# Hybrid SSD, attention and expert layer: smaller first loads, two single-use weight buffers, a split last projection, and another way to mark the chosen experts

## The edit

- The first four weight slots come from an input laid out on the host as the buffers hold them (`w_lat`); the first slot and the transposed x are loaded in smaller pieces, with the gain `g_mix` in front of x. TensorE's start no longer waits for the constants.
- Two further buffers of 1 MiB (`head`) take expert slots 16 and 17 of the stream. They are used once; all later slots go through the ring of 16, two places earlier. Some small tensors of the front part move into memory that the expert part reuses.
- The last of the four products with `w_o` (tokens 128 to 255, columns 512 to 1023) is made as two products of 256 columns, each with its add, its turn and its part of the logits.
- The chosen experts are marked by replacing the four largest logits (`match_replace`) and comparing with the logits; indices and one-hot rows are made later.
- TensorE's first expert group is unrolled ahead of its loop, which has one more, empty turn at the end.
- The last weight slot is loaded in two halves, each with its own semaphore, and the output is stored in four pieces instead of two.

```diff
@@ -107,8 +108,8 @@
        ("S0 S1 yT0 yT1 yT2 yT3 S2 S3 ssdout0 PT0 PT1 ssdout1 O0 O1 S4 S5 PT2 ssdout2 PT3 PT4 O2 PT5 O3 O4 O5 ssdout3".split())]
     + [("mlaout0", "dve"), ("mlaout2", "dve"), ("mlaout1", "dve"), ("mT0", "act"), ("mT2", "act"), ("mlaout3", "dve"),
        ("wo0", "dve"), ("mT1", "act"), ("mT3", "act"), ("wo1", "dve")]
-    + [("wo2", "dve"), ("x2T0", "act"), ("x2T1", "act"), ("x2T2", "act"),
-       ("logits0", "dve"), ("wo3", "dve"), ("x2T3", "dve"), ("rank0", "dve"), ("logits1", "dve"), ("rank1", "dve")])
+    + [("wo2", "dve"), ("x2T0", "act"), ("x2T1", "act"), ("wo3", "dve"),
+       ("x2T2", "act"), ("logits0", "dve"), ("wo4", "dve"), ("x2T3", "dve"), ("x2T4", "dve"), ("rank0", "dve"), ("logits1", "dve"), ("rank1", "dve")])
 INDEX = {name: n for n, (name, _) in enumerate(PRODUCTS)}
 ORDINAL = {name: sum(e == engine for _, e in PRODUCTS[:n]) for n, (name, engine) in enumerate(PRODUCTS)}
 
...
@@ -390,13 +400,23 @@
         def nth(i, j, last=False):
             return HALF + EJ * i + j - (HALF if last else 0) if i >= 0 else j - 6
 
-        def place(n):
-
-            return (n + RAW) % RING
-
-        def ring_slot(n):
-
-            r = place(n)
+        def in_head(n, first):
+
+            return first and RING <= n < RING + HEAD
+
+        def use(n, first):
+
+            return n if first and n < RING else n - HEAD
+
+        def place(n, first=False):
+
+            return (use(n, first) + RAW) % RING
+
+        def ring_slot(n, first=False):
+
+            if in_head(n, first):
+                return head[:, n - RING, :]
+            r = place(n, first)
             return raw[:, r, :] if r < RAW else raw_more[:, r - RAW, :]
 
...
@@ -442,49 +463,70 @@
                     load_slot(e, n)
 
 
-            for h in range(2):
-                sp_.dma_start(hraw[:, 4 * h:4 * h + 4, :], xT_in[:, 4 * h:4 * h + 4, :]).then_inc(xT_got[h], 16)
-                front_load(h)
-            for t in range(TT):
-                sp_.dma_start(resid[:, t, :], x[P * t:P * t + P, :]).then_inc(x_in[t], 16)
-            for n in range(2, NF - 4):
+            sp_.dma_start(gain_tokens[:, 0:KD + 512], xT_in[:, 0:KD + 512]).then_inc(xT_got[0], 16)
+            sp_.dma_start(raw[:, 0, 0:2 * CA], w_lat[0, :, 0:2 * CA]).then_inc(first_in, 16)
+            sp_.dma_start(gain_tokens[:, KD + 512:KD + 1024], xT_in[:, KD + 512:KD + 1024]).then_inc(xT_got[1], 16)
+            sp_.dma_start(raw[:, 0, 2 * CA:4 * CA], w_lat[0, :, 2 * CA:4 * CA]).then_inc(raw_in[0], 16)
+            sp_.dma_start(gain_tokens[:, KD + 1024:], xT_in[:, KD + 1024:]).then_inc(xT_got[2], 16)
+            for n in range(1, 4):
+                cols = FRONT_SLOTS[n][4]
+                if n == 2:
+                    for t in range(TT):
+                        sp_.dma_start(resid[:, t, :], x[P * t:P * t + P, :]).then_inc(x_in[t], 16)
+                sp_.dma_start(raw[:, n, 0:4 * cols], w_lat[n, :, 0:4 * cols]).then_inc(raw_in[n], 16)
+            for n in range(4, NF - 4):
...
             for n in (NF - 4, NF - 3):
                 front_load(n)
             for n in range(5, RING - RAW):
-                load_slot(0, n)
+                load_slot(0, n, True)
             for n in (NF - 2, NF - 1):
                 front_load(n)
             sp_.wait_ge(filled, INDEX["mlaout3"] + 1)
             for n in (2, 3):
-                load_slot(0, n)
+                load_slot(0, n, True)
             for m in range(NF - RAW, NF):
                 sp_.wait_ge(filled, INDEX[FRONT_SLOTS[m][5]] + 1)
-                load_slot(0, RING - RAW + m % RAW)
+                load_slot(0, RING - RAW + m % RAW, True)
+                if m == NF - RAW + 3:
+                    sp_.wait_ge(filled, INDEX["mT3"] + 1)
+                    load_slot(0, RING, True)
+            load_slot(0, RING + 1, True)
+            for n in range(RING + HEAD, HALF + GE * EJ):
+                sp_.wait_ge(w_free, n - HEAD + 1 if n < 2 * RING + HEAD else n + 1)
+                load_slot(0, n, True)
             sp_.wait_ge(routed, 1)
             runs = sp_.value_load(loadi[0:1, 1:2], min_val=0, max_val=PASSES * EXPERTS)
             with sp_.Fori(0, PASSES) as b:
                 with sp_.If(runs > b * EXPERTS):
-                    with sp_.Fori(0, NG - 1) as g:
-                        rest_of_group(b * NG + g, g * GE)
+                    with sp_.Fori(0, NG - 2) as g:
                         start_of_group(b * NG + g + 1, g * GE + GE)
+                        rest_of_group(b * NG + g + 1, g * GE + GE)
                     G, e, skipped = b * NG + NG - 1, EXPERTS - GE, nth(GE - 1, 6)
+                    start_of_group(G, e)
                     rest_of_group(G, e, range(RING, skipped))
                     with sp_.If(runs > b * EXPERTS + EXPERTS):
                         rest_of_group(G, e, range(skipped, HALF + GE * EJ))
                         start_of_group(b * NG + NG, 0)
+                        rest_of_group(b * NG + NG, 0)
                     with sp_.Else():
                         for j in (10, 11):
                             n = nth(GE - 1, j, last=True)
                             sp_.wait_ge(w_free, G * (GE * EJ) + n + 1)
-                            sp_.dma_start(ring_slot(n), w_down[EXPERTS - 1, j - 8]).then_inc(raw_in[place(n)], 16)
+                            if j == 10:
+                                sp_.dma_start(ring_slot(n), w_down[EXPERTS - 1, j - 8]).then_inc(raw_in[place(n)], 16)
+                            else:
+                                sp_.dma_start(ring_slot(n)[:, 0:D], w_down[EXPERTS - 1, j - 8, :, 0:D]).then_inc(raw_in[place(n)], 16)
+                                sp_.dma_start(ring_slot(n)[:, D:2 * D], w_down[EXPERTS - 1, j - 8, :, D:2 * D]).then_inc(last_in, 16)
             for t in range(TT):
-                sp_.wait_ge(y_added, runs * 4 + 4 + 2 * t + 2)
-                sp_.dma_start(out[P * t:P * t + P, :], resid[:, t, :]).then_inc(stored, 16)
-            sp_.wait_ge(stored, 16 * TT)
+                for s in range(2):
+                    cols = slice(512 * s, 512 * s + 512)
+                    sp_.wait_ge(y_added, runs * 4 + 4 + 2 * t + s + 1)
+                    sp_.dma_start(out[P * t:P * t + P, cols], resid[:, t, cols]).then_inc(stored, 16)
+            sp_.wait_ge(stored, 16 * 2 * TT)
 
 
         @block.gpsimd
...
@@ -818,7 +859,7 @@
             want_sqrt()
             def square_half(t, s):
 
-                act.wait_ge(emptied["dve"], ORDINAL[f"wo{2 * t + s}"] + 1)
+                act.wait_ge(emptied["dve"], ORDINAL[f"wo{2 * t + s + (t and s)}"] + 1)
                 act.activation(x2n[:, t, 512 * s:512 * s + 512], resid[:, t, 512 * s:512 * s + 512], ACT.Square,
                                accum_out=stat[:, 20 + 2 * t + s:21 + 2 * t + s]).then_inc(x2_sq, 1)
 
@@ -907,10 +948,9 @@
                 dve.tensor_scalar(stat[:, b], stat[:, a], 1.0 / n, EPS, ALU.mult, ALU.add).then_inc(done, 1)
 
             dve.memset(stat[:, 58:59], 1.0).then_inc(one, 1)
-            dve.wait_ge(gmix_in, 16)
             for k in range(KD):
-                if k % 4 == 0:
-                    dve.wait_ge(xT_got[k // 4], 16)
+                if k in (0, 2, 4):
+                    dve.wait_ge(xT_got[k // 2], 16)
                 dve.tensor_scalar(hraw[:, k, :], hraw[:, k, :], gmix[:, k:k + 1], None, ALU.mult).then_inc(hraw_done, 1)
             dve.wait_ge(x_sq, TT)
             mean_eps(slice(0, 2), slice(2, 4), D, x_ms)
...
@@ -1178,19 +1219,24 @@
                                          op0=ALU.mult, op1=ALU.add).then_inc(emptied["dve"], 1)
                 dve.wait_ge(emptied["dve"], ORDINAL[f"logits{t}"] + 1)
                 settle(dve.max(out=top[:, t, :], in_=lg[:, t, :]))
+                dve.tensor_copy(topr[:, t, 0:TOPK], top[:, t, 0:TOPK]).then_inc(top_kept, 1)
+                dve.wait_ge(top_kept, t + 1)
+                settle(dve.match_replace(out=rest[:, t, :], in_to_replace=topr[:, t, :], in_values=lg[:, t, :], imm_value=-3.4028235e38))
+                dve.tensor_tensor(pickedb[:, t, :], rest[:, t, :], lg[:, t, :], ALU.not_equal).then_inc(picked_done, 1)
+                dve.tensor_scalar(tg[:, t, 4:5], top[:, t, 0:1], -1.0, None, ALU.mult).then_inc(top_done, 1)
+
+            def experts_of(t):
+
                 settle(dve.max_index(out=topi[:, t, :], in_max=top[:, t, :], in_values=lg[:, t, :]))
                 settle(dve.tensor_copy(topf[:, t, :], topi[:, t, :]))
-                dve.tensor_scalar(tg[:, t, 4:5], top[:, t, 0:1], -1.0, None, ALU.mult).then_inc(top_done, 1)
                 experts = iota_e[:, :].unsqueeze(1).to_broadcast([P, TOPK, EXPERTS])
                 settle(dve.tensor_tensor(onehot[:, t, :, :], experts,
                                          topf[:, t, 0:TOPK].unsqueeze(2).to_broadcast([P, TOPK, EXPERTS]), ALU.is_equal))
-                settle(dve.tensor_reduce(picked[:, t, :], onehot[:, t, :, :].rearrange("p k e -> p e k"), AX.X, ALU.add))
```

(143 more changed lines are left out.)

39 lines of the change are left out of this document (11 added, 28 removed).

## What the kernel has to compute

```python
h = rms_norm(x, g_mix[l])
proj = h @ w_in[l]
...
y_ssd = ssd_branch(z, xbc, dt_raw, ...) @ w_ssd_out[l]
y_mla = mla_branch(q_lat, kv_lat, k_rope, ...) @ w_mla_out[l]
g = jax.nn.sigmoid(gate_logits)
merged = g[..., :d] * y_ssd + g[..., d:] * y_mla
x = x + merged @ w_o[l]
h2 = rms_norm(x, g_ffn[l])
# moe
logits = h2 @ w_router + b_router
top_vals, top_idx = lax.top_k(logits, 4)
gates = jax.nn.softmax(top_vals, axis=-1)
# each of 32 experts, on its tokens
gu = xb @ w_gate_up[e] + b_gate_up[e]            # 1024 x 2048
glu = jnp.minimum(gu[..., :1024], 7.0)
lin = jnp.clip(gu[..., 1024:], -7.0, 7.0)
act = glu * jax.nn.sigmoid(1.702 * glu) * (lin + 1.0)
y = act @ w_down[e] + b_down[e]                  # 1024 x 1024
x = x + gate-weighted sum of the y of each token
```

## The kernel as it stood

| | us |
|---|---|
| median of 3 runs (lowest, highest) | 1247.14 (1246.72, 1247.87) |
| the profiled execution | 1247.06 |
| its span in the profile | 1245.3 |
| TensorE (PE) busy | 1183.6 (95%) |
| VectorE (DVE) busy | 374.1 (30%) |
| ScalarE (ACT) busy | 231.3 (19%) |

### Profiler output for the unedited kernel

How to read it: one execution, slowest core, us unless ns; L and a number is a source line. 1 busy time by engine, 2 the same in 40 slices (tenths; PEclk the granted TensorE clock), 3 DMA queues, 4 the chain that set the end, 5 groups by cost and what they waited for, 6 DMA issues and landing times.

```text
span 1245.3 us, 14345 instructions
## 1 busy us (share of the span) xinstructions
PE 1183.6 (95%) x5057; PEld 465.1 (37%) x5057; DVE 374.1 (30%) x793; ACT 231.3 (19%) x475; POOL 66.5 (5%) x63
## 2 busy tenths in 40 slices
PE   8999999999999999999899899999999999999987
PEld 5665555545433333332232223223322322232222
DVE  1459522311523222232222222222322132213222
ACT  1334242102411211211021012101210210021011
POOL 1057400001100000000000000000000000000000
PEclk9999999999999999999999999999999999999999
DMA  8644313295699999999999999999999999999997
GB/s 309 225 157 183 136 68 136 74 384 217 243 422 426 427 427 427 428 427 428 427 428 427 428 427 429 427 428 428 427 428 427 428 428 427 427 428 427 429 427 297
DMA packets 79066, 448.00 MB, mean 360 GB/s; under 512 B 8928, under 2 KB 11392, under 8 KB 29888
## 3 DMA queue, kind: packets, MB, share of 16 engines
q1 hardware_dynamic: 75856, 444.69, 86.1%
q10 hardware_dynamic: 3184, 2.99, 0.8%
HBM read 446.58 MB, written 1.06 MB: 359 GB/s over the span
## 4 chain that ended last, share of the span: by engine, by line
PE 49%; SPq 30%; DMA 17%; issue 2%; DVE 0%; ACT 0%; DVEq 0%
SPq L428 30%; PE bank L1357 15%; PE bank L1704 13%; DMA raw_more<-in_w_gate_up 12%; PE bank L1726 6%; DMA raw<-in_w_gate_up 4%; PE bank L1387 3%; PE bank L1690 3%; PE bank L1625 2%; PE bank L1749 2%; PE bank L1735 1%; DMA raw<-in_w_in 1%; PE bank L1472 1%; PE bank L1541 0%; PE bank L1566 0%
## 5 line engine op out<-in xcount | busy, mean ns | idle before, releaser
L1704 PE MATMUL bank<-raw_more,x_ 128*64 128x512 f32 x1296 | 307.9, 602 | 19.5 <-DMA raw_more<-in_w_gate_up 16.9
L1357 PE MATMUL bank<-raw,arena 128*128 128x512 f32 (+2 forms) x452 | 190.5, 581 | 3.3 <-DMA raw<-in_w_in 3.3
L1704 PE MATMUL bank<-raw,x_ 128*64 128x512 f32 x752 | 179.9, 603 | 10.3 <-DMA raw<-in_w_gate_up 9.1
L1704 PEld LDWEIGHTS bank<-raw_more,x_ 128*64 128x64 f32 x1296 | 81.4, 136 | 195.6 <-issue 119.5
L1726 PE MATMUL bank<-raw_more,mid 128*64 128x512 f32 x624 | 147.0, 600 | 6.5 <-DMA raw_more<-in_w_down 6.5
L1262 DVE TENSOR_TENSOR resid<-bank,resid 128x512 f32<-128x512 f32 x132 | 85.0, 686 | 206.8 <-PE bank L1749 206.8
L1357 PEld LDWEIGHTS bank<-raw,arena 128*128 128x128 f32 x452 | 86.2, 193 | 100.0 <-issue 93.6
L1726 PE MATMUL bank<-raw,mid 128*64 128x512 f32 x400 | 93.7, 600 | 12.1 <-DMA raw<-in_w_down 12.1
L1280 DVE TENSOR_TENSOR gu<-bank,bgu 128x512 f32<-128x512 f32 x64 | 44.3, 692 | 198.1 <-PE bank L1735 198.1
L810 ACT ACTIVATE sg<-gu 128x256 f32<-128x256 f32 x64 | 26.6, 415 | 394.6 <-DVE gu L1283 394.6
L1253 DVE TENSOR_SCALAR give<-slot_no,posl,gatel 128x128 f32<-128x128 f32 x70 | 20.9, 344 | 240.0 <-PE bank L1742 234.9
(11 more groups left out here) (268 smaller groups left out, 720.8 us busy)
## 6 DMA issues: line engine op xcount, KB each, us to landing
raw_more<-in_w_gate_up SPq DMA_DIRECT2D x162, 1024.0 KB, 25.9
raw<-in_w_gate_up SPq DMA_DIRECT2D x94, 1024.0 KB, 26.6
raw_more<-in_w_down SPq DMA_DIRECT2D x78, 1024.0 KB, 26.0
raw<-in_w_down SPq DMA_DIRECT2D x50, 1024.0 KB, 26.6
raw<-in_w_in SPq DMA_DIRECT2D x18, 1024.0 KB, 6.7
raw<-in_w_ssd_out SPq DMA_DIRECT2D x4, 1024.0 KB, 5.9
raw<-in_w_mla_out SPq DMA_DIRECT2D x4, 1024.0 KB, 6.5
raw<-in_w_o SPq DMA_DIRECT2D x4, 1024.0 KB, 6.9
```

Of the source, the lines that this page charges most:

```text
L1357: ins = pe.matmul(o[:, 0:width], src[:, k, P * t:P * t + P], front_slot(s)[:, kk, c0:c0 + width], start=(k == 0), stop=(k == total - 1))
L1704: ins = pe.matmul(pgu[hf][CAP * part:CAP * part + CAP, :], xT[:, k, i, :], w[:, a:a + 512], start=(k == 0), stop=(k == KD - 1))
```

## Forecast, written ahead of the run

From about 350 us the weight stream at 427 GB/s was taken to set the end. Buffers 4.9, routing 2.0, start 1.7 and tail 1.0 sum to 9.6 us, giving 1237.5 us, range 1234.3 to 1241.3.

## Measured

The kernel now needs 0.52% less time.

| | before | after |
|---|---|---|
| median, us (lowest, highest; runs) | 1247.14 (1246.35, 1247.87; 5) | 1240.36 (1240.01, 1240.96; 5) |
| profiled execution, us | 1247.06 | 1240.36 |
| its span, us | 1245.3 | 1238.6 |

The ratio after to before is 0.9948, with a 95% interval of 0.9935 to 0.9961: 6.8 us faster, where 9.6 were forecast.

A forecast was written before the change was run, and what follows sets the result against it.

The forecast's parts named there:

- two more weight buffers: Weight stream: slots 16 and 17, 1 MiB each, fetched in nearly empty stretches, take 4.9 us off the saturated stream.
- a shorter routing: Routing: two short operations replace the second choose, and the last projection is made in halves; 2.0 us gained in all.
- an earlier start: Start: smaller first pieces let TensorE begin near 5 us instead of 8.64; gain 1.7 us.
- a shorter tail: Tail: fewer products behind the last landing and a smaller last store, 1.3 us, less 0.3 for another loop turn: 1.0.
- the fall from 18 buffers to 16: Ring soon after 360 us: about five loads are in flight, so two fewer starve nothing and the whole 4.9 stays.
- wait for the second weight slot: Start: after beginning near 5 us, TensorE waits for this slot until about 10 us by estimate, leaving 1.7 gained.
- the split of the last projection with what follows it: Routing: halves shorten the add, turn, copy and logits behind the projection; put at 1.2 us of the 2.0.
- Marking the chosen experts by replacing the four largest logits: Routing, second choose (316.9 to 318.96): two short operations replace index search, one-hot and reduction; about 0.8 us less.
- The half slot: Tail: half of a slot's products lie behind the last landing instead of all; 1.3 us together with the smaller store.
- The one more, empty turn of TensorE's loop: Tail: one more turn of TensorE's loop costs 0.3 us.
- a slower stream: Weight stream: at 422 GB/s some 890 us become 10.5 longer, time about 1253 us; slower overall given 0.02.

## Afterwards

### Why the forecast had the right side and was 2.8 us too large

The forecast was 1237.5 us, 9.6 us less than 1247.1, made of four terms: two more weight buffers 4.9, a shorter routing 2.0, an earlier start 1.7, a shorter tail 1.0. The measured gain was 6.8 us.

**The bound, and the main cause, were right.** The forecast held that the weight stream sets the end and that two more buffers take their own size out of it. The kernel is bound by its weight stream, which ran at 427 GB/s from about 350 us to the end both before and after. The two single-use buffers let 2 MiB of it be fetched in gaps before the stream is continuous: by 427 GB/s 4.9 us. With the buffers taken out and all else of the change kept, the kernel took 1245.37 us instead of 1240.36: 5.0 us (4.7 when each is taken against the kernel before on its chip), and the last wait for a weight slot ended 5.2 us later (1224.13 for 1218.92). This is the main cause of the measured gain: without the buffers the change is worth 2.1 us. It was also right that the fall from 18 buffers to 16 starves nothing: loads issued from 364 to 376 us landed after 8.8 us instead of 12.9, and the stream still moved 426 GB/s.

**The start came out larger than forecast, and its mechanism was only half right.** The forecast let TensorE begin earlier, wait for the second weight slot until about 10 us, and then work on: a gain of 1.7, which fits the average pace of the kernel before (40 of its 48 products behind 10 us). The traces show 2.48 (the scale product, which ends the start, at 26.18 us before and 23.70 after). The wait is there, but until 11.23 us. What the forecast did not see is TensorE's pace: in the kernel before, the first products, from 8.64 to about 13.4 us, ran at half of it, a weight load every 0.67 us where the later ones follow each other after 0.31. The column of the granted clock reads 1.00 there, so the half pace is shown by durations alone. The 48 products of the start took 17.54 us before; in the changed kernel the 40 behind the wait took 12.47, which makes 15.0 for 48. By this estimate the half pace costs 2.6 us, as much as the whole gain of the start: without it, and with its second slot in by 11 us, the kernel before would have been as early although it begins 2.5 us later. In the changed kernel the first eight products cannot cost this, because TensorE stands until 11.2 us in any case: with the gain loaded on its own they ran at half pace and the scale product came at 23.68, in the profile of the changed kernel at full pace and it came at 23.70. At the same average pace, the wait until 11.23 instead of 10 would have left only some 0.4 us of the 1.7; that the forecast lies as near the measured size as it does is in part luck.

With the whole start of before put back the kernel took 1242.26 us where the changed kernel took 1240.03 in the same run, 2.2 us; in an earlier run on the same chip it took 1240.6. The old loads alone, with the gain still inside x, cost 0.7 us, the gain's own load alone nothing. Whether the parts really don't add up, or the half pace happened to last for different times, is not settled.

**The routing was taken too large.** Forecast 2.0, measured 0.84 between the two traces (the gather's first product 3.32 us earlier, 2.48 of it from the start). The step that failed is the split of the last projection with what follows it, put at 1.2 us: between the traces the stretch up to the scaled logits got 0.49 shorter, since TensorE's wait for the add fell only from 0.79 to 0.30 us and the logits' products kept it busy for 1.95 us, where it had been 2.00. This part was not undone by itself. Marking the chosen experts by replacing the four largest logits gave 0.48 of the forecast 0.8: from the scaled logits to the rank product (each token's place in its expert's list) it took 1.58 instead of 2.06 us. The compare that marks the experts took 0.52 us for tokens 128 to 255, but 0.19 for tokens 0 to 127, where GpSimd was idle; in the slow case it ran beside GpSimd's cast of the tokens, and both ended near 315.4 us. The last 0.13 was lost in placing the tokens. The Trainium skill (GPSIMD Engine Reference, 1. Specifications) says that GpSimd shares its SBUF interfaces with VectorE and lists instructions with two SBUF inputs among those that contend; this compare has two, and the trace agrees (0.52 us beside GpSimd's cast, 0.19 without it).

**In the changed kernel the new marking is worth more than it gained.** With the old marking put back alone the kernel took 1242.31 us, 2.0 more. VectorE's cast then took 0.80 us beside GpSimd, which made the gather 1.2 us late, and TensorE's granted clock fell to 0.50, 1.2 GHz, from about 319 to 322 us, behind a stretch in which it had been idle twice for over 1 us, which made the first expert product 2.1 us late. The kernel before had the same marking with neither (cast 0.18 us, granted clock 1.00). So 1.0 us of the 2.1 is the clock's, and of the gather's 1.2 only about the 0.5 by which the two markings differ in length; the rest is a price that only the mixture pays. The Trainium skill (TensorE: Matmul & The Clock Gate, Part 1) describes such a gate, which halves TensorE's clock after idleness; the granted clock of this run agrees.

**The tail had the wrong sign.** Forecast 1.0 us gain; the traces show 0.3 loss. The half slot was to take half of its products from behind the last landing, but that landing is not on the path: behind the last wait for gate and up weights (1218.9 us) TensorE has its own work until 1230.7, and the last down products start without a wait. With the slot in one piece the kernel took 1239.97 us, no more than with the halves. The one more, empty turn of TensorE's loop was put at 0.3 us and cost 0.84: idle time before the last scatter (the product that brings the last expert's rows to their tokens) 1.68 us instead of 0.83. With the turn and the branch around it taken out it was 0.85 and the kernel took 1239.18 us. The stores in quarters go with 0.54 us gained, from the last scatter to the end of the span 6.19 us (1238.6 less 1232.41) instead of 6.73.

**What stays open.** Start, routing and buffers make 8.2 us of earlier supply (3.3 and 4.9), and the stream's bytes are through 7.9 us earlier, but the last wait for a landing ends only 7.0 us earlier in one profile and 7.3 in a second one of the same kernel. Since the buffers keep theirs, this 0.9 to 1.2 us is missing from what start and routing won: without the buffers the gather was 3.2 us earlier than before, the last landing 1.8. A part is the spread between executions, about 0.3. The traces place the rest near the end: gate and up loads issued from 1180 to 1200 us took a median of 28.5 us to land, against 27.0 to 27.3 before, while the stream ran at its old rate. What makes them late was not found. The last slot's halves were tried as a cause, and their removal changed no more than that spread. That a first run with the whole start put back was only 0.2 us slower than the changed kernel, and the later one 2.2, is not explained either; the half pace, which is there in some profiles and not in others, is a candidate that was not tested.

The way in which the forecast saw the time end on the other side, a slower stream, did not happen: no slice after the eleventh is below 426 GB/s but the last.

### What to carry to other kernels

Where a saturated transfer stream sets the end, count what moves bytes out of it: two buffers filled in earlier gaps were worth their size over the stream's rate, nearly or wholly, and a ring may even shrink afterwards as long as some loads stay in flight. In the tail, ask of each piece which wait ends last; a landing behind 12 us of other work is worth nothing in halves, while 0.8 us of loop control ahead of the last product is paid in full. At the start, look at the durations of the first products before counting on an average pace. Undo parts both singly and together, and more than once: here two parts of the start cost 0.7 and 0.0 alone and 2.2 or 0.2 together, and one part undone cost more than it had gained.

### What the runs showed of the hardware that was not expected

- TensorE's first products after its short opening burst ran at half pace (a weight load every 0.67 us, later 0.31) while the granted clock in the profile read 1.00. It was so in eight of eleven profiles, and in three of the seven whose first pieces are small it was not.
- The granted clock fell to 0.50 for about 3 us at the gather when two idle times of TensorE, 1.23 and 1.03 us, stood around four small rank products and four fillers. In the changed kernel, with no idle time ahead of the rank products and 1.01 us ahead of the gather, it stayed at 1.00, and so it did in the kernel before with 0.36 and 0.88.
- One empty turn of a loop, with a branch around its body, cost TensorE 0.84 us.
- Some of VectorE's small operations take much longer beside GpSimd's split: a compare 0.52 instead of 0.19 us, a cast 0.80 instead of 0.18, the one-hot compare for the gather 1.37 instead of 0.42. Others do not (a reduction 0.37 us both ways). The compare and the cast end within 0.05 us of GpSimd's instruction beside them, as if they waited for its end.
